# Weight pieces laid out as one block per partition: 16 KB packets in place of 4 KB packets

**Profile.** The page is one execution under the profiler, slowest core; times in us unless marked ns, Lnnn a source line. Parts: engine busy times, 40 slices in busy tenths (PEclk is TensorE's granted clock), DMA queues, the critical chain, the costliest instruction groups (busy, mean ns, idle before and its releaser), DMA issues.

```text
span 923.7 us, 24636 instructions; the slowest of 8 cores (913.4 to 923.7 us)
## 1 busy us (share of the span) xinstructions
PE 873.8 (95%) x7116; PEld 621.9 (67%) x7116; DVE 710.7 (77%) x1396; ACT 779.6 (84%) x1562; POOL 417.7 (45%) x833
## 2 busy tenths in 40 slices
PE   5579979999999999999999999999999999999996
PEld 1356847667676767767677776767676776867672
DVE  4557658787878878787887878788787878787784
ACT  2578758989989898998989898898989899897993
POOL 3215426355353635436364534536363553634572
PEclk9789989999999999999999999999999999999999
DMA  9999944342334234343433234343323324333113
GB/s 202 181 185 184 195 82 115 92 91 63 101 70 98 65 86 98 71 87 70 99 92 80 78 84 87 70 107 70 98 64 88 98 70 88 69 76 103 42 36 104
DMA packets 95254, 88.61 MB, mean 96 GB/s; under 512 B 74129, under 2 KB 74641, under 8 KB 95121
## 3 DMA queue, kind: packets, MB, share of 16 engines
q1 hardware_dynamic: 87152, 71.52, 32.1%
q0 software_dynamic: 7824, 15.47, 10.8%
q10 hardware_dynamic: 146, 0.05, 0.0%
HBM read 67.88 MB, written 16.78 MB: 92 GB/s over the span
## 4 chain that ended last, share of the span: by engine, by line
PE 71%; DMA 8%; issue 7%; ACT 7%; DVE 4%; SPq 1%; POOL 1%; DVEq 0%; ACTq 0%; POOLq 0%
PE pb L273 26%; PE pb L258 11%; PE pb L421 8%; PE pb L407 8%; DMA xl<-x 6%; PE pb L289 6%; DMA PT<-P 2%; PE pb L267 2%; PE pb L396 2%; PE pb L268 1%; PE pb L385 1%; DVE P L1335 1%; PE pb L376 1%; SPq L1959 1%; ACT LA L758 1%
## 5 line engine op out<-in xcount | busy, mean ns | idle before, releaser
L273 PE MATMUL pb<-ht,W 128*128 128x256 bf16 x3072 | 359.3, 273 | 4.9 <-ACT sgl L784 3.9
L273 PEld LDWEIGHTS pb<-ht,W 128*128 128x128 bf16 x3072 | 298.2, 98 | 53.3 <-issue 8.7
L1204 DVE SCALAR_TENSOR_TENSOR LU<-pb,PV,LU 128x256 f32<-128x256 f32 x384 | 170.8, 476 | 43.6 <-ACT LU L741 29.9
L258 PE MATMUL pb<-ht,W 128*128 128x259 bf16 x1024 | 138.2, 283 | 8.8 <-DVE MGB L1366 3.4
L1686 POOL TENSOR_TENSOR LM<-LM,IU 128x256 f32<-128x256 f32 x128 | 91.5, 724 | 104.6 <-ACT LM L775 104.4
L407 PE MATMUL pb<-W,sgl 128*128 128x512 bf16 x512 | 121.6, 381 | 1.6 <-DMA W<-w 1.0
L421 PE MATMUL pb<-W,sgx 128*128 128x512 bf16 x512 | 120.5, 379 | 0.0
L258 PEld LDWEIGHTS pb<-ht,W 128*128 128x128 bf16 x1024 | 100.0, 100 | 28.6 <-issue 10.3
L1226 DVE TENSOR_TENSOR_SCAN LM<-LA,HST,LM 128x256 f32<-128x256 f32 x128 | 100.7, 797 | 3.5 <-POOL LM L1686 2.4
L1678 POOL CAST UB<-LU 128x256 bf16<-128x256 f32 x128 | 51.7, 412 | 104.9 <-DVE LU L1204 104.9
L1695 POOL TENSOR_TENSOR sgl<-sgl,LM 128x256 bf16<-128x256 bf16 x128 | 88.3, 690 | 0.8 <-ACT sgl L784 0.8
(11 more groups left out here) (137 smaller groups left out, 1486.8 us busy)
## 6 DMA issues: line engine op xcount, KB each, us to landing
xl<-x SPq DMA_DIRECT2D x64, 512.0 KB, 4.9
out<-xl SPq DMA_DIRECT2D x31, 512.0 KB, 2.9
W<-w POOLq DMA_DIRECT2D x12, 1024.0 KB, 27.7
WKV<-wkv POOLq DMA_DIRECT2D x2, 1024.0 KB, 28.1
W2G<-w SPq DMA_DIRECT2D x2, 1024.0 KB, 15.2
MX<-mem SPq DMA_DIRECT2D x2, 512.0 KB, 6.5
WAI<-wai POOLq DMA_DIRECT2D x1, 512.0 KB, 21.0
PT<-P SPq DMA_TRANSPOSE x32, 3.3
```

What stands on the lines that cost most here:

```text
L258: m = e.matmul(out=PB[b][:, 0:T + 3], lhsT=W1[:, P_L + c // 4, dc, (c % 4) * 128:(c % 4 + 1) * 128], rhs=HT[t % 2][:, dc, HALO - 3:HALO + ...
L273: m = e.matmul(out=PB[b][:, off + i * T:off + (i + 1) * T], lhsT=W1[:, piece, dc, (c0 + i) * 128:(c0 + i + 1) * 128], rhs=HT[t % 2][:, dc, ...
L1204: m = e.scalar_tensor_tensor(out=LU[:, n % 4, :], in0=PB[b][:, kk:kk + T], scalar=pv(PV_CONVW + 4 * c + kk), in1=LU[:, n % 4, :], op0=ALU. ...
```

**Timings so far.**

| what | value |
|---|---|
| time, median of 3 runs | 921.75 us (921.5 to 923.06) |
| the profiled execution: its time / its span on the slowest core | 925.27 us / 923.7 us |
| spans of the 8 cores | 913.4 to 923.7 us |
| busy share of the span: TensorE / ScalarE / VectorE / GpSimd | 95% / 84% / 77% / 45% |
| software DMA queue (weights): packets, MB | 7824, 15.47 |
| hardware DMA queue q1: packets, MB | 87152, 71.52 |
| PE busy in 0 to 20, 20 to 40, 40 to 60 us | 11.29, 10.81, 11.70 us |
| PE busy in 60 to 80, 80 to 100, 100 to 120, 120 to 140 us | 17.83, 18.80, 18.61, 15.23 us |
| DMA share in 0 to 20 / 20 to 120 / 120 to 140 us | 0.90 / 1.05 to 1.08 / 0.37 |

**Computes.**

```python
h = rms_norm(x, norm_g)
u_lru, q, k, v, g_lr, q_xa, gate = split(h @ w_in)            # w_in: 1024 x 4624
y_lru = rg_lru(causal_conv4(u_lru))                            # gated linear recurrence
y_gla = gla(q, k, v, g_lr)                                     # chunked linear attention, 64 positions per chunk
y_xa  = cross_attention(q_xa, rms_norm(mem) @ w_mem_kv)        # 256 memory tokens, 4 heads
y = concat(y_lru, y_gla, y_xa) * silu(gate)                    # 2048 wide
out = rms_norm(x + y @ w_out, final_norm_g)                    # w_out: 2048 x 1024
```

**Change tried.** The host lays out every piece but the first three to be loaded (0, 1 and 7 of `W1`) so that a partition's 4096 values lie together in DRAM. A row of the load is then 16 KB of float32 in one run; before, it was four runs of 4 KB, from four blocks. The halves of `W2G` become 8 KB runs. The bytes in SBUF, the issuing engines, the order of the issues and all waits are as before.

```diff
+EARLY = (0, 1, 7)
+LATE = tuple(p for p in range(9) if p not in EARLY)
...
-    w1_d = dram("w1", [9, 4, 128, 1024])
+    w1e_d = dram("w1e", [len(EARLY), 4, 128, 1024])
+    w1_d = dram("w1", [9 - len(EARLY), 128, 4096])
-    wkv_d = dram("wkv", [2, 4, 128, 1024])
-    w2_d = dram("w2", [4, 4, 128, D])
+    wkv_d = dram("wkv", [2, 128, 4096])
+    w2_d = dram("w2", [3, 128, 4 * D])
+    w2g_d = dram("w2g", [2, 128, 2 * D])
...
             def w1l(p):
-                e.dma_start(out=W1[:, p, :, :].rearrange("p (c i) n -> p c (i n)", i=2), in_=w1_d[p].rearrange("c p n -> p c n")).then_inc(ld_w1[p], 16)
+                if p in EARLY:
+                    e.dma_start(out=W1[:, p, :, :].rearrange("p (c i) n -> p c (i n)", i=2), in_=w1e_d[EARLY.index(p)].rearrange("c p n -> p c n")).then_inc(ld_w1[p], 16)
+                else:
+                    e.dma_start(out=W1[:, p, :, :].rearrange("p c n -> p (c n)"), in_=w1_d[LATE.index(p)]).then_inc(ld_w1[p], 16)
 
             def wkvl(i):
-                e.dma_start(out=WKV[:, i, :, :].rearrange("p (c i) n -> p c (i n)", i=2), in_=wkv_d[i].rearrange("c p n -> p c n")).then_inc(ld_wkv[i], 16)
+                e.dma_start(out=WKV[:, i, :, :].rearrange("p c n -> p (c n)"), in_=wkv_d[i]).then_inc(ld_wkv[i], 16)
...
-                e.dma_start(out=W2[:, 4 * r:4 * r + 4, :], in_=w2_d[r].rearrange("c p n -> p c n")).then_inc(ld_w2[min(r, 2)], 16)
+                e.dma_start(out=W2[:, 4 * r:4 * r + 4, :].rearrange("p c n -> p (c n)"), in_=w2_d[min(r, 2)]).then_inc(ld_w2[min(r, 2)], 16)
...
-                e.dma_start(out=W2G[:, :, :], in_=w2_d[2][2 * i:2 * i + 2].rearrange("c p n -> p c n")).then_inc(ld_w2g, 16)
+                e.dma_start(out=W2G[:, :, :].rearrange("p c n -> p (c n)"), in_=w2g_d[i]).then_inc(ld_w2g, 16)
```

More of the change, by code:

```diff
@@ L2071, in host_layout @@
     cols = [(O_LRU, 512), (O_LRU + 512, 512)] + [(O_GATE + 512 * i, 512) for i in range(4)] + [(O_V, 512), (O_Q, 512), (O_XQ, 512)]
-    w1 = np.stack([win[:, :, o:o + n].reshape(4, 2, 128, 512).transpose(0, 2, 1, 3).reshape(4, 128, 1024) for o, n in cols])
+    w1e = np.stack([win[:, :, cols[p][0]:cols[p][0] + 512].reshape(4, 2, 128, 512).transpose(0, 2, 1, 3).reshape(4, 128, 1024) for p in EARLY])
+    w1 = np.stack([win[:, :, cols[p][0]:cols[p][0] + 512].transpose(1, 0, 2).reshape(128, 4096) for p in LATE])
     wgl = np.tile(win[:, :, O_GLR:O_GLR + 16].transpose(1, 0, 2), (1, 1, 2))
-    wkv = f(inp["w_mem_kv"][0]).reshape(4, 2, 128, 2, 512).transpose(3, 0, 2, 1, 4).reshape(2, 4, 128, 1024)
-    w2 = f(inp["w_out"][0]).reshape(4, 4, 128, D)
+    wkv = f(inp["w_mem_kv"][0]).reshape(8, 128, 2, 512).transpose(2, 1, 0, 3).reshape(2, 128, 4096)
+    w2r = f(inp["w_out"][0]).reshape(4, 4, 128, D)
+    w2 = np.stack([w2r[r].transpose(1, 0, 2).reshape(128, 4 * D) for r in (0, 1, 3)])
+    w2g = np.stack([w2r[2][2 * i:2 * i + 2].transpose(1, 0, 2).reshape(128, 2 * D) for i in range(2)])
     wai = np.stack([f(inp["lru_w_a"][0]), f(inp["lru_w_i"][0])]).transpose(2, 0, 1, 3).reshape(128, -1)
@@ L2093, in host_layout @@
         "mem": f(inp["mem"][b]),
+        "w1e": f(w1e),
         "w1": f(w1),
@@ L2097, in host_layout @@
         "w2": f(w2),
+        "w2g": f(w2g),
         "wai": f(wai),
```

**Effect.** Run time went up by 0.71%.

The changed kernel takes 928.43 us (median of 4 runs, 927.26 to 930.47), the kernel before 921.98 us in the same comparison: a ratio of 1.0071 with a 95% interval of 1.005 to 1.0091, 6.5 us slower.

What follows compares the result with a forecast made beforehand. Weight pieces saturate the 16 DMA engines from 3.7 to about 120 us, TensorE nearly full from 60 us. KTM stall +7, PT wait -4, piece waits -1 gave about +2 to +3 us: 924.5 us, between 914 and 936.

Steps and rivals of the forecast that it cites:

- The cost of a packet: Weight queue on the DMA engines: 16 KB packet 0.77 us against 0.85 for four of 4 KB, some 8 us over eleven pieces.
- a line through two sizes: DMA packet time fitted through small transpose packets (about 270 B, 36 ns) and 4 KB weight packets (213 ns).
- The fixed time of some 25 ns: Size-independent part of each DMA packet's time, estimated from packets of about 270 B and 4 KB.
- The idea of turns: Weight and transpose queues alternate packets close to one for one; KTM needs some 32 turns per engine, 26 us behind 16 KB.
- When KTM lands: First KTM transpose, issued at 66.2 us, lands at 88 to 90 us as the weight queue drains; PE stalls 6 to 8.
- The gain behind PT: PE's 4.2 us idle behind the first PT transpose mostly vanishes with the queue emptier: minus 4 us.
- its case without a stall: Weight queue already drained at 66 us or engines not held by 16 KB packets: KTM in time, only savings stay, 917 us.
- The waits for pieces: PE's waits for weight pieces themselves sum to 2 us; the change saves 1 us of them.
- The sum: Whole kernel: +7 for the KTM stall, -4 behind PT, -1 for piece waits, about +2 to +3 us.
- The rival: Arbiter lets no 16 KB packet hold an engine, or weight queue drained at 66 us: 917 us; faster had chance 0.33.

**Why the prediction was right about the direction and short on the size.**

The forecast was 924.5 us, slower by 2 to 3 us, in 914 to 936 us; 928.43 us was measured, 6.5 us slower. The main cause is the one that was forecast: the first transpose of the keys (`KTM`) shares the DMA engines with weight packets, packet for packet, and behind 16 KB packets it landed 24.8 us after its issue and not 13.1 (means of 8 cores), so TensorE stood for 9.1 us near 82 us. With 16 KB packets only on the four pieces queued around that moment (both of `WKV`, 5 and 4 of `W1`) the kernel took 927.78 us, 1.0068 of the kernel before and so the whole loss; with 8 KB packets in place of all the 16 KB ones it took 921.86 us, no loss.

- **The cost of a packet.** Forecast: 0.77 us for a 16 KB packet against 0.85 us for four of 4 KB. Measured: 0.81 us. The forecast drew a line through two sizes. Its weight point, 213 ns, came again as 0.21 us in 68 to 79 us; the small packets moved 0.05 MB in 181 packets in 66 to 74 us, 276 B each, and 0.12 MB in 467 packets in 72 to 78 us, 257 B and 32 ns each (15.6% of 96 us / 467). The 379 B that 0.42 MB / 1109 give for the earlier trace rows are a mean with the end of `W2G` in it (0.16 MB in 55 packets in 105 to 108 us). The fixed time of some 25 ns that the line left, and on which the saving stood, was an estimate: two packets of 4 KB took 0.42 us and one of 8 KB 0.38, but two of 8 KB took 0.76 and one of 16 KB 0.81. And no bandwidth came of it: in 68 to 79 us the kernels wrote 1.85 and 1.86 MB, and in 60 to 68 us, with the weights alone on the engines, 1.36 and 1.29 MB. The idea of turns was right for `KTM`, as the runs bear out: in 72 to 78 us 471 weight packets went by beside 467 of the transpose at 4 KB, 258 beside 257 at 8 KB and 130 beside 131 at 16 KB.
- **When KTM lands.** Forecast: 88 to 90 us, once GpSimd, which waits for the state update that reads `KTM`, had stopped to issue pieces and the queue had drained. Measured on the slowest core: 91.5 us, and the last queued piece landed at 91.4 us. Right mechanism, drained later: on all eight cores `KTM` landed within 0.3 us of the last queued piece, at 90.2 to 93.3 us. On the slowest core its packets began to move only near 70 us, over 4 us after the issue, so 32 turns of 0.81 us would have lasted to about 96 us. The wait was forecast as 6 to 8 us and was 7.9 to 10.9 us on the eight cores, 9.1 in the mean.
- **What follows the stall.** This term was missing. While TensorE stood, its granted clock fell to 0.50 (0.93 in 80 to 85 us, 0.50 in 85 to 95) and stayed there until past 95 us; 32 matmuls that took 3.65 us before took 5.55 us. From the state product (the one that reads `KTM`) to the first product of the second tile's low-rank gate the eight cores needed 15.4 us before and 17.2 us after (means). The shift between the kernels was 9.44 us at the state product and 11.27 us there, 1.83 us more.
- **The gain behind PT.** Forecast: minus 4 us, since the first transpose of the attention probabilities (`PT`) would meet an emptier queue. Measured: PE's wait behind it went from 4.1 to 0.2 us in the mean. Right in size, but the forecast booked it as a gain of the layout, kept even in its case without a stall (917 us), and the runs show no such gain without the stall. With the four queued pieces put back to 4 KB, the `KTM` wait was gone, `PT` met 16 KB packets, TensorE waited up to 17.2 us for it and the kernel took 932.3 us; with the first `KTM` transpose left out (and zeros read in its place) TensorE waited 15.2 us behind `PT` on the slowest core. Both kernels had been expected at 917 to 922 us. Turns of 0.81 us do not describe that wait: on the slowest core of the first of the two the traffic fell to 37 GB/s meanwhile, and why is open.
- **The waits for pieces.** Forecast: minus 1 us. They were 0 to 2.2 us on single cores and 0 to 0.3 us after; small.
- **The sum.** The issues of the second tile's and the third tile's `KTM` stand 8.1 and 6.4 us apart between the kernels, in the mean of the cores. So 9.44 + 1.83 - 4.86 = 6.41, where the forecast had 7 - 5 and took 2.75 for it. The 4.86 us given back are what is left in this sum; 3.9 of them are the shorter wait behind `PT`, the rest was not traced. That 6.4 comes so near to the difference of the medians (6.45) is in part luck: at the end of the same two executions the spans of the cores stand 4.6 us apart in the mean, as the profiled execution of the kernel before took 925.27 us, 3.5 us above its median. The term that was mis-sized is the first: "PE stalls 6 to 8 us, and everything after it slides". The stall measured 9.1 us, and the 1.8 us that followed in which the clock was low were left out.
- **The rival.** Either the packets do not hold an engine, or the queue is empty by 66 us: 917 us. Neither was so. A weight packet held an engine for 0.81 us, and in 72 to 78 us 130 of them still moved. Long packets on only the three pieces that load before the first transpose, and 8 KB runs for `W2G`, gave 922.37 us against 921.45 us: no saving.

**What to carry to other kernels.**

Here two queues that share the DMA engines shared them by packets, not by bytes: 130 weight packets of 16 KB beside 131 small ones in 6 us, and 471 of 4 KB beside 467. The DMA transpose of `KTM`, many small packets, paid one of the neighbour's packets for each of its own. So before making packets longer, count the turns of the small transfers that are in flight and awaited, and take turns times the added time of a packet as an estimate of their delay, up to when the long queue runs dry. For `KTM` at 8 KB this sum gave 5.4 us and 5.2 were measured; at 16 KB it gave 19 us, and 11.7 were measured, as the long queue ran dry; for `PT` behind 16 KB packets the counts of the two queues were not one to one, and it did not hold. And take away such a wait with care: the stall may be what drained the queue for the next transfer, whose wait then grows; here the kernel with only the first wait repaired took 932.3 us, 4 us more than the one with neither repaired.

**What the runs showed of the hardware.**

- Packets of 16 KB brought the core no more traffic than those of 4 KB, and packets of 8 KB some 1 and 5% more: 1.36, 1.37 and 1.29 MB written in the 8 us from 60 us with 4, 8 and 16 KB packets (the weight queue at 107.0, 104.5 and 98.2%), and 1.85, 1.95 and 1.86 MB in the 11 us from 68 us, at 0.21, 0.38 and 0.81 us a packet.
- A transpose of some 1050 small packets (`PT`) that took 3.3 us in later tiles (the median of 32) took 33.5 us behind 16 KB packets, and on the eight cores of one execution anything from 11.6 to 33.5 us; in the kernel before, with 4 KB packets, the eight lay within 16.5 to 18.8 us. The kernel's time is the slowest core's. On that core the traffic fell from 161 to 37 GB/s during the wait, and a small packet took 0.28 us where one took 0.03 us before the change (15.6% of 96 us / 467, in 72 to 78 us); the cause is open.
- After a stop of 10.6 us TensorE resumed at a granted clock of 0.50 (in 90 to 95 us; 0.71 in 95 to 100): its first three groups of matmuls took 0.64, 1.92 and 5.55 us, where before the change the same took 0.42, 1.07 and 3.65.
